# Scores of two neighbouring heads issued together on the two row halves of TensorE

## What was changed

The function that issues scores is now called in even steps only and issues units u and u+1: for each block of queries the product of the even head (partitions 0 to 63, bank 4) is followed by the product of the odd head (partitions 64 to 127, bank 5). Before it, TensorE waits until both banks are read, that is, until VectorE has read unit u-1. Each head's last product raises `scores_ready`, so the readers' counts are as before. Products, their number and their sizes stay the same.

```diff
             def scores_a(u):
                 g, h, n = UNITS_A[u]
                 if h == 0 and (n or 0) == 0:
                     taken(pe, f"qkv{g}_8")
                     taken(pe, f"qkv{g}_9")
                 if u >= 2:
-                    pe.wait_ge(scores_read, u - 1)
-                b = ps[:, 4 + u % 2, :]
-                lo, c = 64 * (h % 2), h // 2
-                q, k = q_g[g][lo:lo + 64, c, :], k_g[g][lo:lo + 64, c, :]
-                if g == 0:
-                    k0, k1 = max(0, n - 1), min(NT, n + 2)
-                    ins = pe.matmul(b[:, 0:P * (k1 - k0)], q[:, P * n:P * (n + 1)], k[:, P * k0:P * k1], start=True, stop=True)
-                else:
-                    for n in range(NT):
-                        t = slice(P * n, P * (n + 1))
-                        ins = pe.matmul(b[:, t], q[:, t], k[:, t], start=True, stop=True)
-                ins.then_inc(scores_ready, 1)
+                    pe.wait_ge(scores_read, u)
+                c = h // 2
+                for n in (n,) if g == 0 else range(NT):
+                    t = slice(P * n, P * (n + 1))
+                    k0, k1 = (max(0, n - 1), min(NT, n + 2)) if g == 0 else (n, n + 1)
+                    o = 0 if g == 0 else P * n
+                    for i in range(2):
+                        q, k = (x[g][64 * i:64 * i + 64, c, :] for x in (q_g, k_g))
+                        ins = pe.matmul(ps[:, 4 + i, o:o + P * (k1 - k0)], q[:, t], k[:, P * k0:P * k1], start=True, stop=True)
+                        if g == 0 or n == NT - 1:
+                            ins.then_inc(scores_ready, 1)
...
             for u in range(NUA + 2):
-                if u < NUA:
+                if u < NUA and u % 2 == 0:
                     scores_a(u)
```

## What the kernel has to compute

```python
def dilated_window_attention(q, k, v, bias_table, window, dil):
    ...
    s = jnp.einsum('bdhnqe,bdhnke->bdhnqk', qs, kb).astype(jnp.float32) * (Dh ** -0.5) + bias[:, None]
    s = jnp.where(valid, s, NEG_INF)
    m = s.max(-1, keepdims=True)
    p = jnp.exp(s - m)
    denom = p.sum(-1, keepdims=True)
    o = jnp.einsum('bdhnqk,bdhnke->bdhnqe', p, vb.astype(jnp.float32)) / denom
    lse = (m + jnp.log(denom))[..., 0]
```

## Baseline

| | |
|---|---|
| median of 3 runs | 2393.61 us (2393.48 to 2396.33) |
| the profiled execution | 2393.96 us, span 2392.1 us |
| TensorE matmul busy | 2159.3 us, 90% |
| TensorE weight load busy | 1234.4 us, 52% |
| VectorE busy | 712.2 us, 30% |
| ScalarE busy | 527.4 us, 22% |
| scores of group 0 (L937) | 48 passes, from 112.1 to 215.5 us |
| scores of groups 1 and 2 (L941) | 96 passes, from 217.4 to 362.4 us |

### One profiled run, no edit

One profiled execution on the slowest core, in us unless ns is written; L12 is line 12 of the kernel. 1 busy time (PEld: TensorE's weight loads), 2 busy tenths in 40 slices (PEclk: granted clock), 3 DMA queues, 4 the chain that ended last, 5 costly groups with the idle time before them and its releaser, 6 DMA issues. The chain is left out here.

```text
span 2392.1 us, 28466 instructions
## 1 busy us (share of the span) xinstructions
PE 2159.3 (90%) x11566; PEld 1234.4 (52%) x11566; DVE 712.2 (30%) x1554; ACT 527.4 (22%) x1219; POOL 303.4 (13%) x313
## 2 busy tenths in 40 slices
PE   7999989999999999968999999959996899999991
PEld 3446744444444588345555555547754555555550
DVE  1044325442664445352101101142125211011104
ACT  2123121022554144112121121130001222112111
POOL 0000000211232311101111111022000111111101
PEclk9999998999999999978999999979997899999996
DMA  9315233132003121138999999971133899999993
GB/s 345 133 39 181 81 142 123 43 133 71 1 1 110 70 92 53 47 141 336 424 423 424 423 424 423 412 271 53 71 114 115 338 422 422 424 423 422 422 413 124
DMA packets 100632, 545.90 MB, mean 228 GB/s; under 512 B 13360, under 2 KB 27481, under 8 KB 66554
## 3 DMA queue, kind: packets, MB, share of 16 engines
q1 hardware_dynamic: 79766, 495.65, 51.3%
q0 software_dynamic: 20384, 48.01, 5.6%
q10 hardware_dynamic: 340, 0.28, 0.0%
HBM read 538.79 MB, written 28.94 MB: 237 GB/s over the span
## 5 line engine op out<-in xcount | busy, mean ns | idle before, releaser
L727 PE MATMUL ps<-arena,ring 128*128 128x512 f32 (+11 forms) x2000 | 609.4, 464 | 10.6 <-DVE arena L2112 2.2
L727 PEld LDWEIGHTS ps<-arena,ring 128*128 128x128 f32 (+3 forms) x2000 | 359.0, 190 | 248.9 <-issue 205.6
L1176 PE MATMUL ps<-ring,arena 128*64 128x256 f32 x3648 | 411.9, 383 | 4.3 <-ACT arena L1598 3.2
L1176 PEld LDWEIGHTS ps<-ring,arena 128*64 128x64 f32 x3648 | 258.2, 138 | 137.6 <-ACT arena L1598 4.0
L808 PE MATMUL ps<-ring,arena 128*128 128x512 f32 (+1 forms) x560 | 249.4, 603 | 6.5 <-DVE arena L2103 4.2
L1189 PE MATMUL ps<-ring,arena 128*64 128x512 f32 x896 | 213.0, 619 | 21.1 <-DMA ring<-in_moe_w_down_dram 21.1
L2253 DVE SCALAR_TENSOR_TENSOR arena<-arena,ps 128x256 f32<-128x256 f32 x78 | 32.9, 421 | 562.6 <-ACT arena L1608 562.6
L2526 POOL DMA_INDIRECT assignment_rows<-arena x78 | 82.0, 1052 | 810.2 <-ACT arena L1614 782.0
L808 PEld LDWEIGHTS ps<-ring,arena 128*128 128x128 f32 (+1 forms) x560 | 102.5, 187 | 140.4 <-issue 140.1
L1176 PE MATMUL ps<-arena 128*64 128x256 f32 x1344 | 151.1, 380 | 0.0
L1189 PEld LDWEIGHTS ps<-ring,arena 128*64 128x64 f32 x896 | 66.3, 143 | 135.3 <-issue 104.2
(11 more groups left out here) (313 smaller groups left out, 1863.4 us busy)
## 6 DMA issues: line engine op xcount, KB each, us to landing
ring<-in_moe_w_gate_dram SPq DMA_DIRECT2D x48, 2048.0 KB, 22.9
ring<-in_moe_w_up_dram SPq DMA_DIRECT2D x48, 2048.0 KB, 26.2
ring<-in_moe_w_down_dram SPq DMA_DIRECT2D x48, 2048.0 KB, 21.2
arena<-in_moe_w_gate_dram SPq DMA_DIRECT2D x16, 2048.0 KB, 23.5
arena<-in_moe_w_up_dram SPq DMA_DIRECT2D x16, 2048.0 KB, 25.0
arena<-in_moe_w_down_dram SPq DMA_DIRECT2D x16, 2048.0 KB, 26.1
ring<-in_ada_w_dram SPq DMA_DIRECT2D x12, 2048.0 KB, 11.9
ring<-in_a_w_in_dram SPq DMA_DIRECT2D x12, 1536.0 KB, 14.9
```

The lines of the kernel that those rows point to most:

```text
L727: ins = pe.matmul(dst, w, m, start=i == 0, stop=i == len(pairs) - 1)
L1176: ins = pe.matmul(ps[CAP * i:CAP * (i + 1), bank_, 256 * j:256 * (j + 1)], rows_t[:, k, :], w[:, k, 256 * i:256 * (i + 1)], start=k == 0, ...
```

## A guess before measuring

The prediction took TensorE to bound the first attention: 12 us gained on scores, less waits of about 2.5, 1 and 0.8 us, net about 8, taken as 7. It expected 2386.5 us, between 2382.5 and 2392.5.

## Measured

Change in run time: -0.41%.

| | before | after |
|---|---|---|
| median of 7 runs | 2393.61 us (2393.35 to 2400.39) | 2387.06 us (2380.13 to 2388.49) |
| the profiled execution | 2393.96 us, span 2392.1 us | 2382.95 us, span 2381.0 us |
| ratio | | 0.9959, 95% interval 0.9946 to 0.9973 |

The kernel became faster by 0.41%, which is 9.8 us of 2393.6 (6.5 to 12.9). Single executions of either kernel spread over some 7 to 8 us, and the two medians of the table lie only 6.6 us apart, so the ratio with its interval and the length of the changed stage say more than one pair of times.

A forecast was written before the change was run, and what follows sets the result against it.

The forecast's parts named there:

- the main mechanism: First attention: score products of two heads, 64 rows each, placed next to each other on different rows, run side by side.
- the order of the passes within a pair: Scores in the first attention: each matmul is two passes, so a pair goes A A B B.
- TensorE is the bound: First attention, 112 to 216 us: TensorE busy 101.69 of 104 us, so time taken from it is gained unless waits replace it.
- A lone pair of heads takes three pass times for its four passes: First attention's scores: only the middle two passes overlap; about 1.23 instead of 1.82 us and 0.91 instead of 1.40 us.
- Group 0: First attention's lone pairs, six of each of two sizes: 6.5 us gained.
- Groups 1 and 2: Their scores: 16 passes in about 1.2 instead of 2.32 us; six pairs, one beside a wait gains nothing: 5.6 us.
- The doubt whether the weight loads could overlap too: Scores of 128-column passes: weight loads may stay in line, so nothing is gained; part of the 2397 us case.
- The waits: First attention: transposes about 2.5 us at two or three places, probability products 1 us, a late modulation sum 0.8 us.
- A modulation sum: First attention: a modulation sum ends late once, costing 0.8 us.
- The value products: Probability products in the first attention: lose the scores ahead of them and wait 0.1 us more a pair, 1 us.
- less than full overlap: Deduction on the whole gain: net about 8 us taken as 7.
- The other side: First attention: row halves don't run together, nothing gained, 4 us of waits remain, about 2397 us; chance of slower 0.09.

## Afterwards

### Why the prediction was right, and where its sizes were off

The forecast was 2386.5 us, 7 us faster. Measured were 2387.06 us, and by the ratio over all runs 9.8 us faster. The direction, the main mechanism and the range held; the order of the passes within a pair did not, and several sizes were off. That the median came within 0.6 us of the forecast is partly luck: the stage gained 9.7 us, and the terms missed in both directions.

**The cause.** TensorE bounds the first attention, and the scores of two heads that lie on different row halves run at the same time. In one trace of each kernel, both with a quick first projection, scores fell from 30.58 to 16.19 us of TensorE's time and transposes by 0.89, and waits rose by 5.92 us; with 0.3 us of the rest the stage, from the first scores to the last small transposes ahead of the next attention, fell from 259.95 to 250.26 us, and the rest of the program, from this stage's end to the last instruction, took 2018 to 2021 us in two traces of either kernel. The same schedule with both heads on the lower rows took 2393.78 us, ratio 0.9995 (0.9986 to 1.0003): without the overlap there is no gain.

**TensorE is the bound (right).** What was taken from it was gained, apart from the waits named below.

**A lone pair of heads takes three pass times for its four passes (wrong).** I took both passes of one head to start ahead of the other head's, A A B B, so that only the middle two overlap, and gave 1.23 and 0.91 us for a pair. It takes 0.92 and 0.70 us, one head's time (0.91 and 0.70): the first passes of both heads start 6 ns apart, and the second ones 6 to 7 ns. Group 0 gained 8.4 us (17.31 to 8.94) in place of 6.5. The Trainium skill, "TensorE: Matmul & The Clock Gate", Part 3, draws the span of products on different rows as one matmul's duration plus about 4 ns for each further tile (part of the array); the starts here lie 6 to 7 ns apart, and the span agrees.

The right price could have been read before the change: in the trace of before, the first two units' scores stood next to each other on the two halves and took 0.70 us for four passes, where one head took 0.70 us for two. That row also shows that this pair had nothing to gain, while I counted all six.

**Groups 1 and 2 (right in mechanism, a little over).** A pair of four blocks takes 1.16 instead of 2.32 us; all six gave 6.0 us (13.27 to 7.25). One lies beside the wait for the modulation sum, which grew from 5.7 to 6.8 us, so 4.9 us were left; I had given 5.6. The doubt whether the weight loads could overlap too is settled: 16 loads take 0.97 us where 8 took 0.96 us. The Trainium skill, "TensorEngine Tiling (Array Packing)", Key Properties, says that different tiles can load weights and multiply in parallel; the trace agrees.

**The waits (4.3 us forecast, 4.85 measured beside the 1.07 by which the long modulation wait grew).** With no projection in between, the transposes wait for ScalarE's exponentials for 1.85 us more, at two places (0.8 and 1.1 us). I had given 2.5 us, from 1.8 us a place at two or three places, which comes to 3.6 to 5.4: the 2.5 did not follow from its own terms. The scores themselves never wait for VectorE to read a bank. A modulation sum comes 0.6 us later against TensorE (0.8 forecast). The value products were under-sized: 2.4 us more in six places, 0.3 to 0.5 us each, where I had given 0.1 us at ten. I had set the copy of the probabilities right behind the transposes and taken too little for what ScalarE does first: it empties the projection's bank (0.60 us for 512 columns). The scores of the second unit used to cover that time.

**Not foreseen.** Where a step has no modulation product, the transposes of the two units now stand back to back, 0.82 us for six instead of 0.49 and 0.55 us: 0.9 us gained.

The terms of the forecast added up to 7.8 us, from which I took another 0.8 for less than full overlap; the overlap was full. Against the 9.7 us measured in the stage, group 0 was 1.9 us short and the transposes 0.9, the projections and small products 0.3; groups 1 and 2 were forecast 0.7 us and the waits 0.55 us too good: 7.8 + 1.9 + 0.9 + 0.3 - 0.7 - 0.55 = 9.65.

**The other side.** The strongest way to a slower kernel was that the rows do not run together, with about 2397 us. The run with both heads on the same rows is that case: 2393.78 us. It does not get slower than before, since two heads in one go take 2.6 us less for the scores (3.1 at equal clock) and the transposes take 0.95 us less, about what the new waits cost (4.3 us).

### What to carry to other kernels

Where two products use half the rows each, put them next to each other on different halves and into different banks, block by block: here the pair cost what one costs, weight loads included, and the time was gained because TensorE was the bound. Look in the trace of before for a place where two such products already meet by chance; its row gives the price. Then ask what the moved product used to cover: each one taken from between two dependent steps can leave their latency bare. Here such waits took back 4.9 us of the 14.4 gained, and a wait that was there before grew by 1.1 us.

### What was not expected of the hardware

- The two passes of a float32 product don't stay together: with A and B on different rows, B's first pass starts 6 ns behind A's first and, with 128 columns, 207 ns ahead of A's second.
- With eight passes of A ahead of eight of B, B's first pass started 6 ns behind A's fifth (by the spacing of the starts), so passes on free rows started ahead of three of A's that stand before them in the program. The Trainium skill, "TensorE: Matmul & The Clock Gate", Part 3, says that matmuls start in strict program order; these records differ from that, and for this case they decide.
- The same projection of 16 passes took 7.13, 8.28 or 8.83 us in one and the same place of different executions, also of the same kernel (8.83 and 7.13 us for the kernel before): a difference of 1.7 us in a single trace is no sign of a change. In the 8.83 us of the kernel before, the granted clock was 0.50 from 115.9 to 119.3 us; where the projection took 7.13 us it was 1.00. Just ahead of the fall TensorE had been busy 2.14 of 3.8 us, but the same two waits (0.67 and 1.57 us) stand in the executions where the clock stayed at 1.00, so no trace here says what decides it.
- Behind the wait of 5.7 to 6.8 us for the modulation sum TensorE runs slower for some microseconds: the value products of 16 passes took 1.98 us there and 1.09 us elsewhere. The windows of before (stretch and length, busy us of each engine, granted clock, DMA) show the lower level, 1.2 instead of 2.4 GHz, already within the wait, while TensorE stood idle, and for 5.5 us behind it, in which TensorE was busy throughout:

```profile
300.30:304.90 4.60, 0.00 (x0) 0.00 (x0) 4.42 (x7) 0.84 (x3) 0.00 (x0) 0.50 1.07 380
304.90:310.40 5.50, 5.48 (x32) 4.82 (x33) 2.21 (x4) 2.14 (x9) 0.00 (x0) 0.50 1.03 410
310.50:330.00 19.50, 19.50 (x58) 9.54 (x58) 4.95 (x7) 4.65 (x18) 0.00 (x0) 1.00 0.29 114
```
